# Shifted key copies by transfer, relu on ScalarE, and earlier norm rows in a decoder block on eight cores

## The chip, the cores and the metric

One Trainium2 chip, eight cores. Each core computes the output of its own 128 tokens; it reads the whole sequence and all weights by itself, and the cores exchange nothing. The metric is the device time of the slowest core in microseconds, as the median of several executions. One execution was also profiled, and its trace is of the slowest core.

## What is computed

One decoder block over x (1024 tokens, width 1024), all in float32:

```
h = layer_norm(x)
proj = h @ w_in         # hg_q, hg_f, hg_i, hg_g, fx_q, fx_k, fx_v, fx_f, gate_a, gate_b
y_a = hgrn2(...)        # gated linear recurrence, 4 heads of 128
y_b = fox(...)          # causal attention with a forget gate, 8 heads of 64
merged = sigmoid(gate_a) * (y_a @ w_a) + sigmoid(gate_b) * (y_b @ w_b)
h = layer_norm(alpha * h + merged @ w_o)
ff = square(relu(h @ w_ff1)) @ w_ff2        # width 4096
ple = sigmoid(h @ w_pg) * (p @ w_p)
out = layer_norm(alpha * h + ff + ple)
```

The attention's logits are q·k / 8 plus a difference of running sums of log-sigmoids, masked causally.

## The kernel before

Every matmul of float32 data is made from three passes over operands split in a high part (rounded to the fast type) and a low part (the rest): high·high, high·low, low·high. So every weight is loaded as it is, **ScalarE casts it into the high part** (`weights_high`), **VectorE subtracts that from the weight and leaves the low part in place** (`weights_low`), and TensorE runs the three passes (`three`, line 479). Weights come in 67 pieces of 1 MB, loaded by SP in the order in which they are used, each into a slot that an earlier piece has left (`SLOTS`); the high parts turn over in a ring of four, so a piece's cast waits until the piece four places before it has been used. Each engine's instructions are written out by hand in one order, and engines wait on each other through counting semaphores.

The stages in order of time: the layer norm of the tokens and the recurrence's inputs, then the recurrence of the core's own tokens, whose seven levels lie between matmuls of the attention's values; the attention's keys, whose weights are pieces 12 and 13 (`W["fk"]`); the attention head by head; the merge and the output product; the second layer norm; the feed-forward and the per-layer embedding's gate; the last norm.

**An attention head.** TensorE computes the scores of head h (`scores`, lines 717 to 719), then a piece of an unrelated product that fills time (`beside`), then the weighing of the values of head h - 1 (`weigh_values`, line 734), then turns the probabilities of head h (`turn_probs`, line 727). VectorE takes the maximum of the scores (line 1461), prepares the low keys of head h + 1 (`keys_low`), makes one piece of low weights (line 1161) and copies the turned probabilities out (line 1432). ScalarE computes the exponential (line 1091), the high keys of head h + 2 (`keys_high`, line 1056), in every second head a gate (`gate_out`), and one piece of high weights (line 886). With 64 channels a head fills only half of the 128 rows of the key tile; the other half of the *low* key tile holds a copy of the head's *high* keys, so that one matmul makes two of the three passes. That copy crosses from one half of the partitions to the other, and VectorE makes it in two casts of 64x512 (line 1412), beside the two subtractions of line 1413.

**The own row's norm.** The core's own tokens, normalized, still need the first norm's gain and bias as rows (`X_G0`, `X_B0`, 0.5 MB each as they are copied to all partitions). SP loads them after weight piece 19, together with the second norm's rows, and GpSimd multiplies and adds (lines 459 and 461). A weight piece is later put over `X_G0`, so SP waits for GpSimd first (line 371). The result is needed only in the second norm.

**The feed-forward's first product** goes over eight blocks of 512 columns (j = 0 to 7), two weight pieces each. For block j TensorE runs the first piece, turns the hidden block j - 1 (`turn_hidden`, line 840), and runs the second piece. VectorE makes two pieces of low weights, the low part of the turned block (line 1535), then relu (line 1547) and square (line 1548) of the finished block. ScalarE casts two pieces of high weights and the high part of the turned block (line 1124).

Of the kernel before, what the change touches and what calls it, by code (L numbers as in the profile page):

```python
# [18 lines left out]
F32 = mybir.dt.float32  # L19
# [142 lines left out]
X_G0, X_B0, X_YBH, X_YBL = A_XL, A_XL + D, A_XL + 2 * D, A_XL + 2 * D + HALF  # L162
# [6 lines left out]
X_PIECES = (X_G2, A_XL + 5 * D, X_G0, A_T + 2 * D, H_QT, A_XL + 6 * D, A_XH + 6 * D, X_SGA, A_T)  # L169


def block_kernel(nc, x, p, ln0_g, ln0_b, w_in, hg_lb, hg_norm_g, fox_fb, w_a, w_b, w_o, ln1_g, ln1_b,
                 w_ff1, w_ff2, w_pg, w_p, ln2_g, ln2_b, c_ident, c_causal, c_masks, c_sel, c_token_mask,
                 c_key_mask, out):
    with ExitStack() as ctx:
# [88 lines left out]
        q_low, q_both, k_high, k_low = sem("q_low"), sem("q_both"), sem("k_high"), sem("k_low")  # L264
        fq_out, fq_turned, fqt_ready = sem("fq_out"), sem("fq_turned"), sem("fqt_ready")
# [12 lines left out]
        hid_ready, hid_turned, hid_hi, hid_lo = (sem(n) for n in ("hid_ready", "hid_turned", "hid_hi", "hid_lo"))  # L278
# [73 lines left out]
        def _(sp):  # L352
            def load_piece(w):
# [14 lines left out]
                elif slot >= RAW_SLOTS:  # L368
                    sp.wait_ge(w_used, W["ga", 0])
                    if slot == RAW_SLOTS + 2:  # L370
                        sp.wait_ge(own_h, 1)
# [45 lines left out]
            for w in range(5, NW):  # L417
                if w == W["fk"]:

                    sp.wait_ge(s_done, NHG)  # L420
                    sp.dma_start(F(T_KMASK)[0:NFX, :], c_key_mask).then_inc(kmask_in, 16)
                load_piece(w)
                if w == W["gb", 0] + 1:

                    sp.wait_ge(w_used, W["ga", 0])
                    sp.dma_start(F(X_G0), row(ln0_g)).then_inc(rows0_in, 16)
                    sp.dma_start(F(X_B0), row(ln0_b)).then_inc(rows0_in, 16)
# [14 lines left out]
        def _(pool):  # L442
# [16 lines left out]
            nc.gpsimd.tensor_tensor(F(A_OWNH), F(A_OWNH), F(X_G0), ALU.mult).then_inc(own_scaled, 1)  # L459
            pool.wait_ge(own_scaled, 1)  # L460
            nc.gpsimd.tensor_tensor(F(A_OWNH), F(A_OWNH), F(X_B0), ALU.add).then_inc(own_h, 1)
# [3 lines left out]
        def _(pe):  # L465
# [240 lines left out]
            def scores(h):  # L706
# [4 lines left out]
                pe.wait_ge(k_low, h + 1)  # L711
                if h:
# [130 lines left out]
            for j in range(FF // HALF):  # L843
# [5 lines left out]
                own_job(bank[j % 2], W["ff1", j], 1, h1_tiles, last=False)  # L849
                if j:  # L850
                    turn_hidden(j - 1)
                pe.wait_ge(h1_lo, 2)
                own_job(bank[j % 2], W["ff1", j] + 1, 1, h1_tiles, first=False, k0=4)
# [14 lines left out]
        def _(act):  # L868
# [188 lines left out]

            for n in range(NPAIR):
                if n == NPAIR - 1:
                    act.wait_ge(w_used, W["fk"] + 2)  # L1060
                else:
                    act.wait_ge(k_done, 2 * n + 2)
                nc.scalar.copy(F(T_K + n * D), pair[n % 2][:, :]).then_inc(k_out, 1)  # L1063
# [23 lines left out]
            for h in range(NFX):  # L1087
# [5 lines left out]
                if h + 2 < NFX:  # L1093
                    keys_high(h + 2)
                if h in (2, 4, 6):
# [32 lines left out]
            for j in range(FF // HALF):  # L1128
                weights_high(35 + 2 * j)
# [512 lines left out]
```

## Time and profile before

| | us |
|---|---|
| median of 3 runs | 467.62 |
| lowest and highest | 466.67, 468.05 |
| the profiled execution, whole | 465.68 |
| its span on the slowest core (core 6) | 463.9 |
| spans of the eight cores | 459.6 to 463.9 |

| engine | busy us | share of the span |
|---|---|---|
| TensorE, matmuls | 421.7 | 91% |
| VectorE | 340.0 | 73% |
| ScalarE | 241.5 | 52% |
| GpSimd | 18.6 | 4% |

The span runs from the first to the last instruction of the core; the whole time contains what lies around it. In the trace PE is TensorE (PEld its weight loads), DVE is VectorE, ACT is ScalarE, POOL is GpSimd and SPq the transfers that SP issues. A matmul's record contains its way through the pipeline, so matmul records overlap, and the distance of starts tells more than a duration. "idle before" names the engine whose work ended a wait.

### The profile page before, as it was taken

What the parts mean: (1) busy time and instruction counts of PE and PEld (TensorE: products, weight loads), DVE (VectorE), ACT (ScalarE), POOL (GpSimd) and SP (SyncE); (2) the same over time, 40 slices, a digit from 0 to 9 for tenths busy, and PEclk for the clock granted to TensorE, in tenths of its full rate; (3) what the DMA queues carried; (4) which work ended last, traced back from release to release, by engine and by line L of the source; (5) the groups of instructions that cost most, each with busy time, mean ns of one, the idle gap of its engine ahead of it and who ended that gap; (6) DMA issues with size and microseconds to landing.
All of it is one profiled execution on the core that took longest, in us unless ns stands there. A gap on an engine that the chain in (4) does not pass through costs nothing.

```text
span 463.9 us, 5518 instructions; the slowest of 8 cores (459.6 to 463.9 us)
## 1 busy us (share of the span) xinstructions
PE 421.7 (91%) x2203; PEld 352.4 (76%) x2203; DVE 340.0 (73%) x435; ACT 241.5 (52%) x295; POOL 18.6 (4%) x16
## 2 busy tenths in 40 slices
PE   1799999998999999999999879988868999999993
PEld 1588887887889999988888768866656777788882
DVE  3887770677895481298206999977989899999865
ACT  3475660634673332257106667643755576687750
POOL 0200000420000000000000230000000000000000
PEclk9999999999999999999999999989989999999998
DMA  7986005000470600092004999874799999999501
GB/s 198 309 257 193 0 1 181 1 0 0 121 247 2 183 1 2 0 260 103 1 0 125 299 303 336 293 233 135 211 324 295 317 338 307 332 311 338 217 0 45
DMA packets 40137, 79.11 MB, mean 171 GB/s; under 512 B 3352, under 2 KB 3752, under 8 KB 40112
## 3 DMA queue, kind: packets, MB, share of 16 engines
q1 hardware_dynamic: 40112, 78.77, 55.0%
q8 instruction: 17, 0.28, 0.2%
q14 instruction: 8, 0.07, 0.0%
HBM read 78.24 MB, written 0.52 MB: 170 GB/s over the span
## 4 chain that ended last, share of the span: by engine, by line
PE 56%; DVE 31%; issue 6%; ACT 4%; DMA 2%; SPq 1%; DVEq 0%; ACTq 0%
PE pair L479 49%; DVE fast L1161 12%; DMA plain<-in_w_in 2%; DVE fast L1413 2%; DVE plain L1278 2%; DVE mx L1461 2%; DVE fast L1412 2%; PE pair L522 2%; DVE plain L1432 2%; PE pair L617 1%; DVE plain L1548 1%; DVE plain L1547 1%; DVE fast L1535 1%; PE pair L734 1%; PE pair L571 1%
## 5 line engine op out<-in xcount | busy, mean ns | idle before, releaser
L479 PE MATMUL pair<-fast 128*128 128x512 f32 (+2 forms) x1656 | 360.4, 375 | 11.9 <-DVE fast L1161 4.3
L479 PEld LDWEIGHTS pair<-fast 128*128 128x128 f32 x1656 | 287.1, 191 | 69.4 <-issue 7.5
L1161 DVE TENSOR_TENSOR fast<-plain,fast 128x2048 fp32r<-128x2048 f32 (+1 forms) x66 | 149.9, 2294 | 12.3 <-ACT fast L886 12.1
L886 ACT CAST fast<-plain 128x2048 fp32r<-128x2048 f32 (+1 forms) x66 | 125.4, 1910 | 48.9 <-PE pair L479 37.6
L920 ACT ACTIVATE plain<-pair,cols 128x128 f32<-128x128 f32 x64 | 23.2, 465 | 10.7 <-PE pair L522 10.5
L1412 DVE CAST fast<-fast 64x512 fp32r<-64x512 f32 x16 | 8.8, 551 | 23.9 <-PE pair L479 23.4
L1063 ACT COPY plain<-pair 128x1024 f32<-128x1024 f32 x4 | 4.1, 1014 | 23.3 <-PE pair L479 23.3
L734 PEld LDWEIGHTS pair<-plain 128*128 128x128 f32 x128 | 15.5, 192 | 0.7
L1266 DVE TENSOR_SCALAR plain<-plain,omlb,lb 128x1024 f32<-128x1024 f32 x4 | 3.2, 812 | 16.9 <-ACT plain L897 16.9
L734 PE MATMUL pair<-plain 128*128 128x64 f32 x128 | 15.1, 271 | 0.0
L891 ACT ACTIVATE rstd<-mv,eps 128x1 f32<-128x1 f32 x10 | 3.1, 310 | 21.2 <-DVE mv L1171 10.1
L1278 DVE TENSOR_TENSOR_SCAN plain<-ones,plain 128x128 f32<-128x128 f32 x32 | 11.6, 436 | 2.3 <-ACT plain L966 2.3
L1091 ACT ACTIVATE plain<-pair,nmx 128x1024 f32<-128x1024 f32 x8 | 8.9, 1111 | 7.6 <-DVE nmx L1462 7.6
L1313 DVE TENSOR_TENSOR plain<-plain 128x256 f32<-128x256 f32 x7 | 3.0, 422 | 12.7 <-PE pair L617 12.7
L459 POOL TENSOR_TENSOR plain<-plain 128x1024 f32<-128x1024 f32 x1 | 5.0, 5024 | 168.2 <-DMA plain<-in_ln_b 168.2
L1432 DVE COPY plain<-pair 128x1024 f32<-128x1024 f32 x8 | 9.7, 1215 | 2.5 <-PE pair L727 2.5
L1214 DVE TENSOR_TENSOR fast<-plain,fast 128x512 fp32r<-128x512 f32 x16 | 11.1, 692 | 0.6
L991 ACT ACTIVATE plain<-plain 128x512 f32<-128x512 f32 x7 | 4.4, 634 | 13.0 <-DVE plain L1314 13.0
L1413 DVE TENSOR_TENSOR fast<-plain,fast 64x512 fp32r<-64x512 f32 x16 | 11.0, 686 | 0.2
L976 ACT ACTIVATE plain<-plain 128x896 f32<-128x896 f32 x4 | 3.8, 953 | 14.0 <-DVE plain L1283 14.0
L727 PE MATMUL pair<-ident,plain 128*128 128x128 f32 x64 | 8.4, 275 | 2.5 <-ACT plain L1091 2.5
L958 ACT ACTIVATE plain<-pair 128x1024 f32<-128x1024 f32 x4 | 4.1, 1015 | 11.4 <-PE pair L479 11.4
(173 smaller groups left out, 351.3 us busy)
## 6 DMA issues: line engine op xcount, KB each, us to landing
plain<-in_w_ff SPq DMA_DIRECT2D x32, 1024.0 KB, 15.9
plain<-in_w_in SPq DMA_DIRECT2D x19, 1024.0 KB, 11.7
plain<-in_w_o SPq DMA_DIRECT2D x4, 1024.0 KB, 16.8
plain<-in_w_pg SPq DMA_DIRECT2D x4, 1024.0 KB, 15.2
plain<-in_x SPq DMA_DIRECT2D x7, 512.0 KB, 14.0
plain<-in_w_in SPq DMA_DIRECT2D x2, 1040.0 KB, 9.7
plain<-in_w_a SPq DMA_DIRECT2D x2, 1024.0 KB, 19.1
plain<-in_w_b SPq DMA_DIRECT2D x2, 1024.0 KB, 15.7
```

What stands on the lines that cost most here:

```text
L479: ins = mm(o, stationary, moving, start=first and i == 0, stop=last and i == 2)
L522: ins = turn(dst[:, k * P:(k + 1) * P], F(x_page(t) + k * P, P), ident[:, :])
L734: ins = mm(o[:, h * HD:(h + 1) * HD], F(X_PT + t * P, P), v_tile(t)[:, h * HD:(h + 1) * HD], start=t == 0, stop=t == TT - 1)
L886: nc.scalar.copy(R(w_hi_at(w), n), F(w_lo_at(w), n)).then_inc(w_hi, 1)
L920: ins = A(F(T_HT[t % 2] + k * P, P), pair[2 + t % 2][:, k * P:(k + 1) * P], ACT.Identity, scale=cols0[:, k:k + 1], bias=cols0[:, KD + k:KD ...
L1161: V.tensor_tensor(R(w_lo_at(w), cut), F(w_lo_at(w), cut), R(w_hi_at(w), cut).bitcast(F32), ALU.subtract).then_inc(w_lo_dve, 1)
L1214: V.tensor_tensor(xl, F(T_HT[t % 2] + hf * HALF, HALF), xh.bitcast(F32), ALU.subtract).then_inc(h_lo, 1)
L1278: ins = V.tensor_tensor_scan(b[:, cols], ones[:, :], b[:, cols], 0.0, ALU.mult, ALU.add)
L1412: V.tensor_copy(R(at, HALF)[head_rows(h + 1), :], R(KEYS[h % 2])[rows, cols].bitcast(F32))
L1413: ins = V.tensor_tensor(R(at, HALF)[rows, :], F(T_K + (h // 2) * D)[rows, cols], R(KEYS[h % 2])[rows, cols].bitcast(F32), ALU.subtract)
L1432: V.tensor_copy(F(X_PT), pair[2][:, :]).then_inc(pt_out, 1)
L1461: then(V.tensor_reduce(mx[:, i:i + 1], pair[1][:, :], AX.X, ALU.max))
```

## The change

1. From head 2 on, the copy of the high keys into the other half of the low key tile is made by two SBUF-to-SBUF transfers, issued by ScalarE right after its own cast of the high keys (`keys_move`); TensorE waits for them ahead of the scores. VectorE keeps the copy for heads 0 and 1 only.
2. The rows of the first norm are loaded into two pages of another region ahead of weight piece 12 (the keys' weights), not after piece 19. SP no longer waits for GpSimd; ScalarE does instead, before it writes the third pair of keys over one of these pages.
3. In the feed-forward's first product relu is done by ScalarE out of PSUM, and VectorE multiplies its result with the block in PSUM. TensorE turns block j - 1 after both pieces of block j. The low and high parts of the turned block move behind the second weight piece on VectorE and ScalarE.

```
-X_G0, X_B0, X_YBH, X_YBL = A_XL, A_XL + D, A_XL + 2 * D, A_XL + 2 * D + HALF
+X_0, X_YBH, X_YBL = A_XL, A_XL + 2 * D, A_XL + 2 * D + HALF
+T_G0, T_B0 = A_T + 2 * D, A_T + 3 * D
...
@@ sync
                     sp.wait_ge(w_used, W["ga", 0])
-                    if slot == RAW_SLOTS + 2:
-                        sp.wait_ge(own_h, 1)
...
                     sp.dma_start(F(T_KMASK)[0:NFX, :], c_key_mask).then_inc(kmask_in, 16)
+                    sp.dma_start(F(T_G0), row(ln0_g)).then_inc(rows0_in, 16)
+                    sp.dma_start(F(T_B0), row(ln0_b)).then_inc(rows0_in, 16)
                 load_piece(w)
                 if w == W["gb", 0] + 1:
 
                     sp.wait_ge(w_used, W["ga", 0])
-                    sp.dma_start(F(X_G0), row(ln0_g)).then_inc(rows0_in, 16)
-                    sp.dma_start(F(X_B0), row(ln0_b)).then_inc(rows0_in, 16)
...
@@ gpsimd
-            nc.gpsimd.tensor_tensor(F(A_OWNH), F(A_OWNH), F(X_G0), ALU.mult).then_inc(own_scaled, 1)
+            nc.gpsimd.tensor_tensor(F(A_OWNH), F(A_OWNH), F(T_G0), ALU.mult).then_inc(own_scaled, 1)
             pool.wait_ge(own_scaled, 1)
-            nc.gpsimd.tensor_tensor(F(A_OWNH), F(A_OWNH), F(X_B0), ALU.add).then_inc(own_h, 1)
+            nc.gpsimd.tensor_tensor(F(A_OWNH), F(A_OWNH), F(T_B0), ALU.add).then_inc(own_h, 1)
@@ tensor, scores(h)
                 pe.wait_ge(k_low, h + 1)
+                if h >= 2:
+                    pe.wait_ge(k_moved[h % 2], 32 * (h // 2))
@@ tensor, the first product
                 own_job(bank[j % 2], W["ff1", j], 1, h1_tiles, last=False)
+                pe.wait_ge(h1_lo, 2)
+                own_job(bank[j % 2], W["ff1", j] + 1, 1, h1_tiles, first=False, k0=4)
                 if j:
                     turn_hidden(j - 1)
-                pe.wait_ge(h1_lo, 2)
-                own_job(bank[j % 2], W["ff1", j] + 1, 1, h1_tiles, first=False, k0=4)
@@ scalar
+            def keys_move(h):
+
+                act.wait_ge(k_high, h + 1)
+                for hf, at in enumerate(KEYS_LOW[h % 2]):
+                    cols = slice(hf * HALF, (hf + 1) * HALF)
+                    act.dma_start(R(at, HALF)[head_rows(h + 1), :].bitcast(F32),
+                                  R(KEYS[h % 2])[head_rows(h), cols].bitcast(F32)).then_inc(k_moved[h % 2], 16)
...
+                if n == 2:
+                    act.wait_ge(own_h, 1)
                 nc.scalar.copy(F(T_K + n * D), pair[n % 2][:, :]).then_inc(k_out, 1)
...
                 if h + 2 < NFX:
                     keys_high(h + 2)
+                    keys_move(h + 2)
...
                 weights_high(35 + 2 * j)
+                act.wait_ge(w_used, W["ff1", j] + 2)
+                if j >= 2:
+                    act.wait_ge(hid_turned, j - 1)
+                A(F(H_HID[j % 2], HALF), bank[j % 2], ACT.Relu).then_inc(hid_relu, 1)
+                weights_high(36 + 2 * j)
                 if j:
                     hidden_high(j - 1)
-                weights_high(36 + 2 * j)
@@ vector, keys_low(h)
-                    V.tensor_copy(R(at, HALF)[head_rows(h + 1), :], R(KEYS[h % 2])[rows, cols].bitcast(F32))
+                    if h < 2:
+                        V.tensor_copy(R(at, HALF)[head_rows(h + 1), :], R(KEYS[h % 2])[rows, cols].bitcast(F32))
@@ vector, the first product
                 weights_low(35 + 2 * j)
+                dve.wait_ge(hid_relu, j + 1)
+                hid = F(H_HID[j % 2], HALF)
+                V.tensor_tensor(hid, bank[j % 2], hid, ALU.mult).then_inc(hid_ready, 1)
+                weights_low(36 + 2 * j)
                 if j:
                     hidden_low(j - 1)
-                dve.wait_ge(w_used, W["ff1", j] + 2)
-                if j >= 2:
-                    dve.wait_ge(hid_turned, j - 1)
-                hid = F(H_HID[j % 2], HALF)
-                then(V.tensor_scalar(hid, bank[j % 2], 0.0, None, ALU.max))
-                V.tensor_tensor(hid, hid, hid, ALU.mult).then_inc(hid_ready, 1)
-                weights_low(36 + 2 * j)
```

## Rows read from the trace of the kernel before

**Rows 1.** Busy time by stretch: an ordinary head, the first product's start, an ordinary eighth.

```profile
core 6: us, PE busy (x) PEld busy (x) DVE busy (x) ACT busy (x) POOL busy (x), PEclk, DMA share, GB/s
288.04:295.08 7.04, 6.67 (x44) 5.74 (x43) 6.93 (x9) 5.64 (x7) 0.00 (x0) 1.00 0.99 288
...
357.50:364.50 7.00, 7.00 (x27) 5.62 (x26) 6.27 (x6) 2.50 (x2) 0.00 (x0) 0.76 0.99 305
396.52:402.85 6.33, 6.17 (x28) 4.82 (x29) 6.29 (x6) 4.30 (x4) 0.00 (x0) 1.00 1.02 337
```

**Rows 2.** Chain that ended last, from the first product's end: start, us, what.

```profile
401.47 0.61 DVE plain L1547
402.10 0.70 DVE plain L1548
...
403.50 52.45 PE pair L479 x228
```

**Rows 3.** Group of the casted key copies: count, busy and mean, idle before.

```profile
L1412 DVE CAST fast<-fast 64x512 fp32r<-64x512 f32 x16 | 8.8, 551 | 23.9 <-PE pair L479 23.4 <-issue 0.3
```

**Rows 4.** Order of time, from the keys of head 6 to its scores.

```profile
286.12 1.03 ACT L1056 CAST fast<-plain 64x1024 fp32r<-64x1024 f32 x1
...
288.04 0.48 PE L717 MATMUL pair<-fast 128*128 128x512 f32 x1
...
289.65 3.07 PE L479 MATMUL pair<-fast 128*128 128x512 f32 x12 [0.37 <-DVE fast L1161]
...
295.08 0.47 PE L717 MATMUL pair<-fast 128*128 128x512 f32 x1
```

**Rows 5.** Order of time, heads 2 to 3 and 6 to 7.

```profile
264.75 0.48 PE L717 MATMUL pair<-fast 128*128 128x512 f32 x1
...
268.53 2.36 POOL L461 TENSOR_TENSOR plain<-plain 128x1024 f32<-128x1024 f32 x1
268.69 2.49 DVE L1412 CAST fast<-fast 64x512 fp32r<-64x512 f32 x1
...
270.47 1.90 ACT L886 CAST fast<-plain 128x2048 fp32r<-128x2048 f32 x1 [6.37 <-DMA plain<-in_w_in]
...
274.37 0.48 PE L717 MATMUL pair<-fast 128*128 128x512 f32 x1
...
304.35 0.55 PE L763 MATMUL pair<-ident,plain 128*128 128x128 f32 x3 [2.06 <-DVE plain L1449]
...
304.65 0.48 PE L717 MATMUL pair<-fast 128*128 128x512 f32 x1
```

**Rows 6.** Groups of ScalarE's casts in the first product.

```profile
L886 ACT CAST fast<-plain 128x2048 fp32r<-128x2048 f32 x18 | 34.4, 1911 | 19.7 <-PE pair L479 19.7
...
L1124 ACT CAST fast<-pair 128x512 fp32r<-128x512 f32 x7 | 4.1, 580 | 1.0 <-PE pair L840 1.0
```

**Rows 7.** Order of time in the first product, first and last turn.

```profile
346.80 8.89 DVE L1161 TENSOR_TENSOR fast<-plain,fast 128x2048 fp32r<-128x2048 f32 x4
...
357.08 0.87 PE L840 MATMUL pair<-ident,plain 128*128 128x128 f32 x4 [2.11 <-DVE plain L1548]
...
402.85 0.42 PEld L840 LDWEIGHTS pair<-ident,plain 128*128 128x128 f32 x4 [0.59 <-DVE plain L1548]
```

**Rows 8.** Transfer rate in 40 equal slices of the span (11.6 us each).

```profile
GB/s 198 309 257 193 0 1 181 1 0 0 121 247 2 183 1 2 0 260 103 1 0 125 299 303 336 293 233 135 211 324 295 317 338 307 332 311 338 217 0 45
```

**Rows 9.** Order of time: the last weight cast.

```profile
445.00 1.92 ACT L886 CAST fast<-plain 128x2048 fp32r<-128x2048 f32 x1 [0.84 <-PE pair L479]
```

**Rows 10.** SP's queue in order of time: two issues of a weight piece.

```profile
254.56 7.63 SPq L373 DMA_DIRECT2D plain<-in_w_a  x1
...
292.75 0.37 SPq L373 DMA_DIRECT2D plain<-in_w_p  x1
```

**Rows 11.** Transfers by source: count, KB each, median us from issue to landing.

```profile
plain<-in_w_ff SPq DMA_DIRECT2D x32, 1024.0 KB, 15.9
...
plain<-in_w_a SPq DMA_DIRECT2D x2, 1024.0 KB, 19.1
...
out_h<-plain SPq DMA_DIRECT2D x2, 256.0 KB, 2.0
```

More of the change, by code:

```diff
@@ L167 @@
 X_MTH, X_MTL = X_KL, X_PT
-X_PIECES = (X_G2, A_XL + 5 * D, X_G0, A_T + 2 * D, H_QT, A_XL + 6 * D, A_XH + 6 * D, X_SGA, A_T)
+X_PIECES = (X_G2, A_XL + 5 * D, X_0, A_T + 2 * D, H_QT, A_XL + 6 * D, A_XH + 6 * D, X_SGA, A_T)
 def block_kernel(nc, x, p, ln0_g, ln0_b, w_in, hg_lb, hg_norm_g, fox_fb, w_a, w_b, w_o, ln1_g, ln1_b,
@@ L264, in block_kernel @@
         q_low, q_both, k_high, k_low = sem("q_low"), sem("q_both"), sem("k_high"), sem("k_low")
+        k_moved = [sem(f"k_moved{i}") for i in range(2)]
         fq_out, fq_turned, fqt_ready = sem("fq_out"), sem("fq_turned"), sem("fqt_ready")
@@ L277, in block_kernel @@
             sem(n) for n in ("r_ready", "h1_ready", "h1_turned", "h1_hi", "h1_lo"))
-        hid_ready, hid_turned, hid_hi, hid_lo = (sem(n) for n in ("hid_ready", "hid_turned", "hid_hi", "hid_lo"))
+        hid_relu, hid_ready, hid_turned, hid_hi, hid_lo = (
+            sem(n) for n in ("hid_relu", "hid_ready", "hid_turned", "hid_hi", "hid_lo"))
         pg_sig, y_ready, stored = sem("pg_sig"), sem("y_ready"), sem("stored")
```

## The prediction

> **What bounds the kernel now.** I read the stages first: the busy time of each engine in chosen stretches [rows 1]. In an ordinary head of the attention VectorE is busy 6.93 of 7.04 us, in an ordinary eighth of the feed-forward's first product (the "ff1 loop" below) 6.29 of 6.33 us. TensorE is close behind in both, with 6.67 and 6.17. So the bound in both loops is VectorE's queue, and TensorE's own work is a floor a little under it: whatever is taken from VectorE pays only down to that floor. The reader should also see the DMA share of 0.99 and more in all these stretches; transfers have no room there.
>
> Next comes the chain that ended last [rows 2]. Through the ff1 loop it runs on VectorE, through relu (0.61) and squaring (0.70) among others; from 403.50 on it is TensorE without a break, 228 matmuls in 52.45 us, which is 0.230 us each. That is the price of a matmul when nothing is late. One weight piece is 12 of them, 2.76 us.
>
> Then the costs on VectorE by group [rows 3], one ordinary head in order of time [rows 4], and the two heads that are far from ordinary [rows 5]. From the scores of head 2 (264.75) to those of head 3 (274.37) go 9.62 us, and from head 6 (295.08) to head 7 (304.65) 9.57.
>
> **The ff1 loop.** Three things change: relu goes from VectorE to ScalarE, the squaring waits for it, and TensorE turns the previous hidden block after both pieces of the next product instead of between them.
>
> Removed from VectorE: one of its operations per eighth, 0.61 us on the chain [rows 2], so 6.33 - 0.61 = 5.72. Added to ScalarE: one 128x512 read of PSUM. No relu is in the trace; the nearest row is the 128x512 cast out of PSUM, 0.58 us [rows 6], and I take that; at the other end I allow twice that, and ScalarE, busy 4.30 of 6.33 [rows 1], would still have the time. TensorE's floor per eighth: 24 matmuls at 0.230 are 5.52, and the weight loads of the four turns take 0.42 [rows 7], together 5.94. That is more than VectorE's 5.72. ScalarE per eighth: first weight cast 1.91, ending 2.0 after piece 1; a wait until piece 2 ends at 2.76; relu 0.58, cast 1.91, hidden cast 0.58 [rows 6], ending near 5.95. It just fits in 5.94 plus the 0.1 by which it lags, and when it slips it makes it up in its wait for piece 2. So the period becomes 5.94, set by TensorE.
>
> The start of the loop is worth more. The first turn began at 357.08 after waiting 2.11 us for the squaring [rows 7], because VectorE had four weight subtractions ahead of it, and afterwards the granted clock averaged 0.76 for 7 us, part of them at 1.2 instead of 2.4 GHz [rows 1]. In the new order TensorE goes on at 354.97 (357.08 - 2.11) with the second piece of eighth 1. That piece needs the third of those four subtractions, which is over by about 353.5 (the four run from 346.80 for 8.89 [rows 7]). It ends at 357.73; the squaring of eighth 0 is done by about 356.4 (relu long before it, then VectorE after the fourth subtraction). The turn ends at 358.15. Six periods of 5.94 bring the seventh turn's end to 393.79, a piece of 2.76 follows, and the last turn starts at 396.55 instead of 402.85 [rows 7]. **Gain 6.3 us.** What hides the moved wait: a hidden block now has a whole piece more before it is turned, and its squaring is done some 2 us ahead.
>
> What is late next would be weights. From the loads' last slices [rows 8] 217 GB/s over 11.6 us are 2.5 MB, at 338 GB/s over by about 436.6, of which the last 3.1 us are norm rows (1.05 MB); the last weight cast began at 445.00 [rows 9]. So 11 us of margin shrink by 6.3 and stay positive.
>
> **The attention heads.** For heads 2 to 7 VectorE loses two casts of 0.42 each; the group's mean of 551 ns contains one of 2.49 [rows 3, 5]. VectorE's 6.93 becomes 6.1. TensorE's floor: the period from 288.04 to 295.08 less its 0.37 of waiting for VectorE's weights [rows 4] is 6.67. An ordinary head therefore gains about 0.37: head 5 to 6 that much, head 3 to 5 together (13.67 against 13.34) 0.33.
>
> Head 2 to 3 has its own cause. ScalarE stood 6.37 us on a weight piece that landed at 270.47, and the exponential of head 2 was queued behind that cast; in the same time a VectorE cast took 2.49 instead of 0.42 beside the GpSimd operation of 268.53 [rows 5]. The change takes two row loads, 1.05 MB, out from in front of that piece; at 288 GB/s [rows 1] that is 3.6 us, less 0.9 for one head's moved keys (0.26 MB) that now mix in. ScalarE resumes 2.7 us earlier, and the GpSimd work is no longer there. Gain 2.7.
>
> Head 6 to 7: the turning of the early outputs waited 2.06 for VectorE [rows 5]. VectorE reaches this scaling earlier by the two casts (0.84) and by starting the head on time instead of about 1.2 late. Gain 2.0. Sum 2.7 + 0.33 + 0.37 + 2.0 = **5.4 us**.
>
> Added: per head ScalarE waits for its own cast, then issues two transfers, each 64 rows of 2 KB, and TensorE waits for their landing. Behind these issues on ScalarE's queue stand a gate's three operations or a weight cast, and then the next exponential, for which TensorE's turns wait. An issue costs 0.37 when SP's queue has room, 7.63 when it has none [rows 10]. I take 0.37, as ScalarE's queue holds nothing else: 0.8 per head onto 5.64 busy in a head with a gate [rows 1], 6.4 of 6.67, so hidden, but barely. From issue to landing the bounds are 2.0 (the store at the end, nothing beside it) and 19.1 (weights behind a full queue) [rows 11]. Time allowed: head 6's cast ended at 287.15 and its scores began at 295.08 [rows 4], 7.9, less 0.7 for two shorter heads and 0.8 for the issues, but the cast also comes about 1 us earlier in its head: 7.4. The transfer's queue is its own, so I put it nearer the store, 4 to 6 us, hidden.
>
> **The norm rows.** The two loads and the two GpSimd operations go to about 150 us, where TensorE runs without waiting and the next weight pieces have tens of us. The GpSimd operation that stretched a cast by 2.07 [rows 5] may now stretch a VectorE operation of the recurrence; I take 0.4, bounds 0 and two such stretches with some 1.5 of cover each, 1.2. SP's wait for the own row goes; nothing was short of that piece.
>
> **Sum.** 6.3 + 5.4 - 0.4 = 11.3. From the profiled execution's 465.68 (a span of 463.9 and 1.8 around it) that gives 454.4; the runs' median is 1.94 higher, so 467.62 - 11.3 = **456.3**.
>
> **Rivals.** *An issue on ScalarE is held by SP's.* SP's issue of 7.63 us shows an issue waiting for room [rows 10]. If only one queue can be served at a time, ScalarE's two issues each wait for the SP issue in progress, some 3.1 us per 1 MB piece at 337 GB/s [rows 1], half of one at the first and all of one at the second: 5 us per head, of which about 2 are idle time of ScalarE, so each affected exponential is 3 late. Two such heads (2 and 3, while the queue is full) eat the 5.4 and 0.6 more: 462.3; four would give 468.3. For it: the issue from 254.56 to 262.19 lies right where head 2's keys would be sent. Against: no other queue appears in the trace, so nothing there shows sharing. By the Trainium skill (Perfetto Trace Analysis, "DMA Instruction — HWDGE") the issuing engines share one descriptor generator, locked until all descriptors of a transfer are out, and the time waiting for that lock is inside the issue's span; on that rule this rival would be the forecast, at 462.3. No run before the change can show it.
>
> *The moved keys land too late*, the rival on the slower side. Above 7.4 us each further us costs one per two heads, three over heads 3, 5 and 7. All gain is gone at 7.4 + 11.3/3 = 11.2; 12 us gives 470, 15.9 as for the feed-forward weights [rows 11] gives 482. For it: DMA 0.99 busy. Against: the long landings are waits in SP's own queue. The Trainium skill (DMA: Bandwidth & Descriptors, "Queues, rings and completion order") has each DMA engine take turns between queues packet by packet, which would keep a small transfer short; the trace has only one data queue and can't confirm it.
>
> *ScalarE becomes the ff1 bound* and the steady periods stay at 6.33: five times 0.39 are lost, 458.3. Against it stands its own wait for piece 2.
>
> **How the numbers follow.** Forecast 0.55, within 453.5 to 458.5; held issues 0.25; late keys 0.08; ScalarE bound 0.07; something else 0.05. The range 453 to 464 leaves out the late keys, the worst of the held issues and a little below, about 0.18. A difference under 0.3% (1.4 us) can't be told from none here. Faster takes the forecast, the ScalarE case and most of the held issues: 0.88; same 0.03; slower 0.09.
>
> **What would show it.** Right: ff1 turns 5.9 us apart with no wait before the first and a clock near 1.00 there; no relu on VectorE; heads 6.7 apart; scores of head 3 about 2.7 earlier within the loop; ScalarE's transfer issues under 0.5 us, landings under 7. Wrong: issues of several us on ScalarE with late exponentials, TensorE waiting for a transfer ahead of the scores, weights arriving after their casts could start in the second product, or TensorE waiting for the recurrence's levels near 160 us.

## The result, and the profile after

Median 461.81 us (458.48 to 462.90, 4 executions) against 467.28 for the kernel before beside it (4 executions): ratio 0.989, interval 0.986 to 0.992, **5.5 us less**. The forecast was 456.3, 11.3 less; the measurement lies inside the range of 453 to 464, but fewer than half of the microseconds came. The profiled execution took 458.48; its slowest core is now core 3. In two of the three groups of runs further down most executions, of the kernel before too, had pairs of cores at a granted clock near 0.94 from the ff1 loop on, so there I compare stages, and the mean spans of cores granted 0.975 or more with twice the standard error.

The cores of that execution; columns: span, mean granted clock.

```profile
core 3: 456.7 us, clock 0.982
core 4: 450.6 us, clock 0.989
...
core 7: 456.1 us, clock 0.985
```

Before, the first and the last core lay 4.3 us apart. Now core 4 is 6.1 us ahead of core 3, and the metric takes the slowest.

To see in which stage the time went I read from the traces, for each core, when the scores of heads 0 and 7 begin (the first of their matmuls), when the second turn of the normalised rows ahead of the ff1 loop begins, when the last hidden block is turned, and the end. Means over the eight cores, in us:

| kernel | to head 0 | head 0 to 7 | to the second turn | ff1 loop to its last turn | to the end | span |
|---|---|---|---|---|---|---|
| before | 251.27 | 53.62 | 38.51 | 57.13 | 61.06 | 461.60 |
| after | 253.59 | 47.95 | 38.19 | 52.96 | 60.99 | 453.68 |
| difference | +2.32 | -5.67 | -0.32 | -4.17 | -0.07 | -7.92 |
| forecast | +0.4 | -5.4 | 0 | -6.3 | 0 | -11.3 |

The heads gave the sum that was forecast. The ff1 loop gave 2.1 less. Ahead of the heads, in the recurrence, 2.3 are lost instead of 0.4. And the mean core gains 7.9 where the timed runs gain 5.5.

**The recurrence.** Before, no matmul of a level waited there, on any core: in the levels between 157 and 167 us VectorE was through with its part 0.92 to 0.95 us before TensorE came to it, on all eight. This margin is called the cover below. Core 6 of before, VectorE's last operation and TensorE's next one:

```profile
157.34 0.45 DVE L1329 COPY_PREDICATED plain<-levels,pair 128x256 f32<-128x256 uint8 x1
...
158.71 1.00 PE L617 MATMUL pair<-plain 128*128 128x64 f32 x8
```

After, core 3, the GpSimd operations first, then VectorE, then TensorE:

```profile
153.19 2.37 POOL L460 TENSOR_TENSOR plain<-plain 128x1024 f32<-128x1024 f32 x1 [59.44 <-DMA plain<-in_ln_b]
155.65 2.44 POOL L462 TENSOR_TENSOR plain<-plain 128x1024 f32<-128x1024 f32 x1
...
154.51 1.33 DVE L1331 TENSOR_TENSOR plain<-plain 128x256 f32<-128x256 f32 x1 [2.35 <-PE pair L618]
155.77 2.60 DVE L1332 TENSOR_TENSOR plain<-plain 128x256 f32<-128x256 f32 x1
...
154.28 3.11 PE L480 MATMUL pair<-fast 128*128 128x256 f32 x24
159.54 1.08 PE L618 MATMUL pair<-plain 128*128 128x64 f32 x8 [2.15 <-DVE plain L1347]
160.42 4.64 PE L480 MATMUL pair<-fast 128*128 128x256 f32 x24
```

Read the ends. The first GpSimd operation ends at 155.56, the stretched VectorE one at 155.84; the second pair ends at 158.09 and 158.37. Both times VectorE is through 0.28 us after GpSimd. The next level then waits 2.15 us, and the matmuls behind it take 4.64 instead of 3.11, as the granted clock fell. The same core, windows around it (busy time of each engine, then PEclk, the granted clock):

```profile
156.00:160.00 4.00, 1.85 (x16) 1.67 (x15) 3.39 (x4) 1.59 (x4) 2.09 (x1) 1.00 0.66 214
160.00:163.00 3.00, 3.00 (x19) 3.00 (x19) 1.78 (x5) 2.01 (x2) 0.00 (x0) 0.61 0.00 0
```

A mean of 0.61 lies between the levels of 1.2 and 2.4 GHz, after a stretch in which TensorE had been busy 1.85 of 4 us. The wait is there on all eight cores, 1.24 to 2.50 us, mean 1.66; the 4.64 on two of them, cores 3 and 7, which are the two slowest.

**The heads.** Core 3: ScalarE's transfers (ACTq) and its cast, then what TensorE waited for, then the landing of the transfers in us.

```profile
266.82 1.10 ACTq L1066 DMA_DIRECT2D fast<-fast  x2
270.66 1.91 ACT L889 CAST fast<-plain 128x2048 fp32r<-128x2048 f32 x1 [3.87 <-DMA plain<-in_w_in]
...
269.01 0.47 PE L720 MATMUL pair<-fast 128*128 128x512 f32 x1 [1.59 <-DMA fast<-fast]
275.37 0.48 PE L720 MATMUL pair<-fast 128*128 128x512 f32 x1
283.42 0.47 PE L720 MATMUL pair<-fast 128*128 128x512 f32 x1 [1.37 <-DMA fast<-fast]
...
303.85 0.55 PE L766 MATMUL pair<-ident,plain 128*128 128x128 f32 x3 [0.58 <-DVE plain L1468]
...
DMA to landing us min/median/max: 5.7/6.4/8.9
```

Of [rows 5], head 2 to 3 takes 6.36 (269.01 to 275.37) instead of 9.62, the 6.37 wait for the weight piece is 3.87, and the 2.06 in front of head 7 is 0.58. New are the waits for the moved keys, 1.59 and 1.37 in front of heads 2 and 4. Over the eight cores head 2 waits on five (0.44 to 1.86), head 5 on all (0.15 to 0.68), heads 3 and 4 on one each.

**The ff1 loop**, TensorE's turns (L843) and pieces, core 3:

```profile
343.10 13.71 PE L480 MATMUL pair<-fast 128*128 128x512 f32 x48
356.65 0.60 PE L843 MATMUL pair<-ident,plain 128*128 128x128 f32 x4
...
362.61 0.60 PE L843 MATMUL pair<-ident,plain 128*128 128x128 f32 x4
...
395.70 0.60 PE L843 MATMUL pair<-ident,plain 128*128 128x128 f32 x4
```

No turn waits; turns are 5.95 to 5.99 us apart (5.96 from 356.65 to 362.61). The group of ScalarE's relu (busy, mean ns, idle before), and the first and a late stretch of the loop, which answers to [rows 1]:

```profile
L1147 ACT ACTIVATE plain<-pair 128x512 f32<-128x512 f32 x8 | 4.8, 599 | 6.4 <-PE pair L480 6.4
...
343.40:350.20 6.80, 6.80 (x21) 5.32 (x20) 6.09 (x4) 3.95 (x3) 0.00 (x0) 0.63 1.01 356
...
392.00:398.00 6.00, 6.00 (x32) 4.92 (x31) 5.74 (x6) 4.93 (x5) 0.00 (x0) 1.00 1.01 336
```

TensorE is busy throughout. The loop starts at a granted 0.63 and later runs at 1.00. The low start is not new: on core 5 of before the clock was 0.50 from 344 to 348 us.

### The profile page after: what moved, and what is told of

It is laid out like the page before. It is cut to its first block, busy times and chain, and to the rows that moved or that the text cites. A ratio compares the mean times of both kernels' runs of the same rounds, so it can differ in the third digit from the quotient of the medians.

```text
span 456.7 us, 5524 instructions; the slowest of 8 cores (450.6 to 456.7 us)
## 1 busy us (share of the span) xinstructions
PE 418.8 (92%) x2203; PEld 351.9 (77%) x2203; DVE 330.7 (72%) x415; ACT 245.4 (54%) x303; POOL 16.1 (4%) x16
## 3 DMA queue, kind: packets, MB, share of 16 engines
q1 hardware_dynamic: 40112, 78.77, 55.2%
## 4 chain that ended last, share of the span: by engine, by line
PE 66%; DVE 17%; DMA 8%; ACT 4%; issue 2%; SPq 1%; ACTq 0%; DVEq 0%
PE pair L480 57%; DMA plain<-in_w_in 7%; DVE fast L1179 6%; DVE plain L1296 2%; DMA fast<-fast 2%; PE pair L737 2%; PE pair L618 1%; PE pair L523 1%; PE pair L843 1%; PE pair L572 1%; DVE plain L1301 1%; DVE plain L1205 1%; ACT plain L979 1%; ACT fast L889 1%; DVE plain L1195 1%
## 5 line engine op out<-in xcount | busy, mean ns | idle before, releaser
L1431 DVE CAST fast<-fast 64x512 fp32r<-64x512 f32 x4 | 1.7, 423 | 23.4 <-PE pair L480 23.4
L1296 DVE TENSOR_TENSOR_SCAN plain<-ones,plain 128x128 f32<-128x128 f32 x32 | 11.6, 435 | 2.3 <-ACT plain L969 2.3
L1480 DVE TENSOR_REDUCE mx<-pair 128x1 f32<-128x1024 f32 x8 | 9.8, 1220 | 3.4 <-PE pair L722 3.4
L979 ACT ACTIVATE plain<-plain 128x896 f32<-128x896 f32 x4 | 3.8, 954 | 14.1 <-DVE plain L1301 14.1
L720 PE MATMUL pair<-fast 128*128 128x512 f32 x16 | 6.9, 429 | 3.1 <-DMA fast<-fast 3.0
```

Source lines behind the costliest of these rows:

```text
L979: A(F(T_KD[i], OWN * P), F(T_KD[i], OWN * P), ACT.Exp).then_inc(kd_exp, 1)
L1296: ins = V.tensor_tensor_scan(b[:, cols], ones[:, :], b[:, cols], 0.0, ALU.mult, ALU.add)
L1480: then(V.tensor_reduce(mx[:, i:i + 1], pair[1][:, :], AX.X, ALU.max))
```

## The experiments

### Each part alone, and GpSimd held back

Four kernels beside 23 executions of before (median 467.27). `only_keys`, `only_rows` and `only_relu` are before plus part 1, 2 or 3 of the change. `gpsimd_late` is after with one line more:

```
             pool.wait_ge(rows0_in, 32)
+            pool.wait_ge(emb_lo, 1)
             nc.gpsimd.tensor_tensor(F(A_OWNH), F(A_OWNH), F(T_G0), ALU.mult).then_inc(own_scaled, 1)
```

> The changed kernel with one wait more: GpSimd begins the own row's multiplication only when the low embedding is ready (about 223 us), where VectorE stands idle for 23 us, instead of amid the recurrence's levels. Theory 1 (the two GpSimd operations hold up VectorE's two-input operations, TensorE waits 1.2 to 2.5 us for a level, and where the wait is over 2 us the clock drops for one group of 24 matmuls and costs 1.5 more): no wait ahead of the level matmuls, the first scores begin about 2.5 us earlier on the mean core and 3.7 on the two slowest, median about 458.5. Theory 2 (the missing microseconds sit in weights that land late in the second product): TensorE's wait goes, the loads are asked for earlier and come no earlier, median unchanged near 461.5.

> The kernel before with the feed-forward part alone: relu on ScalarE, the turn after both pieces. Theory 1: that part gives what the two traces show for it, 5.3 to 6.3 us, median 461 to 462. Theory 2 (weights land late once the loop is faster): under 4 us, and ScalarE waits for feed-forward weights.

> The kernel before with the transferred key copies alone, norm rows loaded and used where they were. Theory 1: the weight piece that held up ScalarE at head 2 still comes late, later by the moved bytes, so only the later heads gain: 0.7 at heads 3 to 6, 2.0 at head 6 to 7, less 1 to 3 us of waiting for landings of 8 us and more at heads 2 and 4; gain 0 to 2, median 465.5 to 467. Rival (the casts on VectorE were the heads' bound as such): gain 4 or more, median 463 or less.

> The kernel before with the earlier norm rows alone, key copies and relu on VectorE. Theory 1: the collision in the levels costs 1.2 to 4 us per core, the earlier landing of the late weight piece and the absence of GpSimd work among the heads give 2.5 to 3: median within 1.5 of the kernel before, TensorE's wait of 1 to 2.5 us for a level is there, and the wait of ScalarE at head 2 is about 3 us shorter. Rival (the rows moved out of the way are pure gain): median 464.5 or less.

| kernel | median | ratio, interval | to head 0 | head 0 to 7 | ff1 loop | mean span |
|---|---|---|---|---|---|---|
| gpsimd_late | 458.08 | 0.979 (0.976 to 0.983) | 251.58 | 48.81 | 52.65 | 452.24 |
| only_relu | 463.76 | 0.992 (0.990 to 0.995) | 251.72 | 53.84 | 53.06 | 458.75 |
| only_keys | 466.01 | 0.999 (0.996 to 1.001) | 251.97 | 53.21 | 57.07 | 461.45 |
| only_rows | 468.37 | 1.001 (0.998 to 1.004) | 255.95 | 50.65 | 57.27 | 463.95 |

A stage that an edit leaves alone still differs by up to 0.7 from one profiled execution to the next (the time to head 0 in `only_keys`).

`gpsimd_late` gains 9.7 us over before, 4.6 (by the ratios) more than the change itself, with the same loads, transfers and relu. The whole came as expected (458.08 for 458.5). Its first scores are back at 251.58, 2.0 earlier where 2.5 was expected. GpSimd now runs at 223 us, ahead of the attention, and the level is as it was; core 3, GpSimd, VectorE, TensorE:

```profile
223.49 2.40 POOL L461 TENSOR_TENSOR plain<-plain 128x1024 f32<-128x1024 f32 x1 [128.28 <-DVE embl L1421]
...
155.98 0.43 DVE L1332 TENSOR_TENSOR plain<-plain 128x256 f32<-128x256 f32 x1 [2.35 <-PE pair L619]
...
158.70 1.00 PE L619 MATMUL pair<-plain 128*128 128x64 f32 x8
```

`only_rows` shows both halves of part 2 at once: the heads gain 2.97 (2.7 was forecast for the weight piece that lands earlier), and the first scores come 4.68 later, 4.0 of it within the levels. The median is within 1.5 of before, as expected; the waits, 1.25 to 3.40, reach further than the expected 2.5. On its core 0 both VectorE operations are caught almost whole:

```profile
154.58 2.40 POOL L460 TENSOR_TENSOR plain<-plain 128x1024 f32<-128x1024 f32 x1 [60.66 <-DMA plain<-in_ln_b]
157.06 2.41 POOL L462 TENSOR_TENSOR plain<-plain 128x1024 f32<-128x1024 f32 x1
...
154.64 2.62 DVE L1324 TENSOR_TENSOR plain<-plain 128x256 f32<-128x256 f32 x1 [2.35 <-PE pair L618]
157.19 2.56 DVE L1325 TENSOR_TENSOR plain<-plain 128x256 f32<-128x256 f32 x1
...
160.92 1.94 PE L618 MATMUL pair<-plain 128*128 128x64 f32 x8 [3.40 <-DVE plain L1340]
162.62 5.41 PE L480 MATMUL pair<-fast 128*128 128x256 f32 x24
```

`only_keys` wins almost nothing: 1.3 by the medians, not clear of the noise, where 0 to 2 was expected. The row loads still stand ahead of the weight piece, so ScalarE waits as before, and the keys of head 2 land late besides; core 0, TensorE and ScalarE:

```profile
269.26 0.76 PE L721 MATMUL pair<-fast 128*128 128x512 f32 x1 [2.53 <-DMA fast<-fast]
...
275.42 1.90 ACT L890 CAST fast<-plain 128x2048 fp32r<-128x2048 f32 x1 [8.77 <-DMA plain<-in_w_in]
```

So parts 1 and 2 need each other for the heads' 5.7. `only_relu` takes 4.07 off the loop, 3.6 off the whole. So its Theory 1 (5.3 to 6.3) missed. Theory 2 has its size, under 4, and half of its sign: on six of the eight cores ScalarE waits for feed-forward weights, 1.2 to 8.6 us in all. But that costs nothing: from the last turn to the end it takes 61.09, before 61.06. What was wrong is the time that the loop was measured against (see below).

### How much GpSimd work it takes

`one_early`: the multiplication stays beside the recurrence, the addition is held back (after it, `pool.wait_ge(emb_lo, 1)` stands ahead of the second operation).

> The changed kernel with only the second of GpSimd's two operations held back to the attention; the first stays beside the recurrence. Theory (each GpSimd operation stretches the VectorE operation that meets it, and a level has little cover): one operation costs half or somewhat less of the two, so the first scores of head 0 start 0.3 to 1.2 us later than with both held back (251.6) and the whole is 0.5 to 2.5 us above it. Rival (any GpSimd work there costs the whole of it, since the pause alone brings the lower granted clock): as with both early, 2.3 us later.

Core 3:

```profile
154.31 2.38 POOL L460 TENSOR_TENSOR plain<-plain 128x1024 f32<-128x1024 f32 x1 [60.12 <-DMA plain<-in_ln_b]
...
154.96 2.02 DVE L1332 TENSOR_TENSOR plain<-plain 128x256 f32<-128x256 f32 x1 [2.35 <-PE pair L619]
...
158.48 1.08 PE L619 MATMUL pair<-plain 128*128 128x64 f32 x8 [0.65 <-DVE plain L1348]
159.37 3.12 PE L481 MATMUL pair<-fast 128*128 128x256 f32 x24
```

Waits of the level over the eight cores: none with both held back, 0 to 1.26 with one early (mean 0.64), 1.24 to 2.50 with both (mean 1.66). Head 0 begins at 252.05, against 251.58 and 251.34 with both held back (the latter `gpsimd_late_again`, of the same group) and 253.59 with both early: +0.5 to +0.7 and +2.0 to +2.3. No core shows the slow group of matmuls. The whole is at a ratio of 0.987 (0.984 to 0.990) to before, against 0.985 (0.981 to 0.988) with both held back, a difference that these runs can't tell from none. In the stage the theory holds, and the rival, in which any GpSimd work costs the whole, falls.

Three cores, core 3 here and in the kernel after and core 0 of `only_rows`, also give the rule of this stage. Stretch is what the VectorE operations took beyond 0.42 each: 1.60 here, 3.09 (0.91 and 2.18) in the kernel after, 4.34 (2.20 and 2.14) in `only_rows`. Waits: 0.65, 2.15, 3.40. The difference is 0.95, 0.94 and 0.94: **a level has 0.95 us of cover, once, and everything above it reaches TensorE.** It is the margin read above from the kernel before. The other cores of the three kernels agree. On 17 of the 24 the difference is 0.94 to 0.97. On four the two GpSimd operations met two different levels, and the second, with a stretch of 0.46 to 0.48, stayed within its own level's cover. On the last three, all of `one_early`, the stretch (0, 0.42 and 0.78) was under the cover, and nothing waited.

### Relu and the order of turns apart

Both on top of `gpsimd_late`. `relu_on_vector` takes relu back to VectorE and keeps the new order of turns:

```
-                A(F(H_HID[j % 2], HALF), bank[j % 2], ACT.Relu).then_inc(hid_relu, 1)
...
-                V.tensor_tensor(hid, bank[j % 2], hid, ALU.mult).then_inc(hid_ready, 1)
+                then(V.tensor_scalar(hid, bank[j % 2], 0.0, None, ALU.max))
+                V.tensor_tensor(hid, hid, hid, ALU.mult).then_inc(hid_ready, 1)
```

> The changed kernel with GpSimd's first operation held back to the attention, and with relu back on VectorE, while the new order of turns stays. Theory (two separate gains in the ff1 loop: the turn order takes away the wait before the first turn, the moved relu takes the period from 6.33 to 5.95): the periods go back to about 6.3, the first turn still waits for nothing, so the loop from the second turn of the hidden block to its last turn takes 2.3 to 2.7 us more than with relu on ScalarE (about 55.2 against 52.65), and the whole about 460.5 against 458.1. Rival (the turn order alone makes the gain, since a hidden block now has a piece more before it is turned, so VectorE's 6.3 is absorbed): the loop stays within 0.5 us of 52.65, the whole at 458. Second rival (the moved relu is all of it): the loop is at 57, the whole at 462.

`relu_old_order` keeps relu on ScalarE and turns the hidden block between the two pieces again:

```
                 own_job(bank[j % 2], W["ff1", j], 1, h1_tiles, last=False)
+                if j:
+                    turn_hidden(j - 1)
                 pe.wait_ge(h1_lo, 2)
                 own_job(bank[j % 2], W["ff1", j] + 1, 1, h1_tiles, first=False, k0=4)
-                if j:
-                    turn_hidden(j - 1)
```

> The changed kernel with GpSimd's first operation held back to the attention, and with the hidden block turned between the two pieces again, as before the change, while relu stays on ScalarE. Theory (relu's move shortens the periods, and the new order of turns is what removes the wait ahead of the first turn): the first turn waits 1.4 to 2.1 us for the squaring again, the later periods are 5.95, and from the second turn of the normalised rows to the last turn of the hidden block it takes 54.0 to 54.7 us, against 52.65 with the new order and 56.95 before; the whole 1.4 to 2.1 us above the kernel with the new order. Rival (the relu on ScalarE alone makes the whole gain): 52.65, and no difference in the whole.

The time from the scores of head 7 to the last turn of the hidden block, on cores granted 0.975 or more: 94.4 to 94.6 with the new order alone (six cores), 91.8 and 91.9 with relu's move alone (two cores), 90.85 with both, 95.64 before (95.1 to 95.2 on six of the eight cores). With the new order alone five of the six cores lose another 1.4 to 2.8 after the last turn, where the other kernels need 61.0. Its mean span is 456.6 (74 core spans of 14 executions, 0.5) against 462.1 (87 of 17, 0.4) for before: 5.5 less, where `gpsimd_late` has 10.8 less than its own runs of before (452.3 against 463.1). (The medians are 468.09 and 475.41. The ratio on record is 1.002, 0.999 to 1.005; it sets executions with cores near 0.94 against four of before without any.)

Core 4 of `relu_on_vector` shows what happens, TensorE and then two windows:

```profile
388.81 0.66 PE L844 MATMUL pair<-ident,plain 128*128 128x128 f32 x4 [0.17 <-DVE plain L1562]
389.22 3.01 PE L481 MATMUL pair<-fast 128*128 128x512 f32 x12
395.14 1.12 PE L844 MATMUL pair<-ident,plain 128*128 128x128 f32 x4 [2.90 <-DVE plain L1562]
...
384.00:391.00 7.00, 6.83 (x33) 5.35 (x32) 6.96 (x7) 5.28 (x5) 0.00 (x0) 1.00 1.02 304
391.00:398.00 7.00, 4.10 (x15) 3.16 (x14) 6.96 (x7) 2.60 (x3) 0.00 (x0) 0.76 1.03 338
```

VectorE is busy 6.96 of 7.00 us, its period is still 6.32 (squarings at 388.06 and 394.39), and TensorE catches up with it. The wait that the new order removes ahead of the first turn stands ahead of the last one, 2.90 us, with a lower clock behind it. **The order of turns only postpones a debt that relu's move has to cancel.** The other way round the gain is nearly whole; core 5 of `relu_old_order`:

```profile
352.45 0.66 PE L844 MATMUL pair<-ident,plain 128*128 128x128 f32 x4 [1.36 <-DVE plain L1563]
...
358.46 0.60 PE L844 MATMUL pair<-ident,plain 128*128 128x128 f32 x4
```

One wait of 1.36 at the start, then periods of 6.0. The expectation for `relu_on_vector` missed: the loop took 56.3 (the six cores), not 55.2, nearer to the second rival's 57. In the mean span it loses 5.3 to `gpsimd_late`, where 2.4 was expected and 4 by that rival. That for `relu_old_order` was half right: 53.67, between its 54.0 and the rival's 52.65. Against the 95.15 of most cores before, relu's move is worth 3.3 and the order 1.0 on top of it, while the order alone, with what it loses after the last turn, is worth less than nothing. By the ratio `relu_old_order` is at 0.984 (0.980 to 0.987) of before. In the mean span the 1.0 does not show: 10.1 less than before (24 spans, 0.8), the kernels of that group with the new order 10 to 11 less (only 2 and 6 spans).

### The moved keys and the weight queue

On top of `gpsimd_late`: `one_transfer` sends the keys of heads 2, 4 and 6 in one transfer of 64 rows by 4 KB, `second_rows_late` loads the second norm's rows after the gates' and output weights, `one_and_rows` does both.

```
+                if h % 2 == 0:
+                    act.dma_start(R(X_KL)[head_rows(h + 1), :].bitcast(F32),
+                                  R(KEYS[0])[head_rows(h), :].bitcast(F32)).then_inc(k_moved[0], 16)
+                    return
...
-                if w == W["gb", 0] + 1:
+                if w == W["p"]:
                     sp.dma_start(F(X_G1), row(ln1_g[0, :])).then_inc(rows1_in, 16)
```

> The changed kernel with GpSimd's first operation held back to the attention, and for heads 2, 4 and 6 the two transfers of 64 rows by 2 KB made into one of 64 rows by 4 KB. Theory (each transfer waits its own turn behind the weight packets already queued, and ScalarE's second issue comes late): landing of the even heads falls from 6.4 to 5 to 6 us, TensorE's waits before the scores of heads 2 and 4 (1.6 and 1.4 us on the slowest core) mostly go, and the whole is 1 to 1.5 us below 458.1. Rival (the landing is set by the bytes that must go through beside the weights): landing and waits as before within 0.5 us, the whole at 458.

> The changed kernel with GpSimd's first operation held back to the attention, and with the other two norm rows (1.05 MB in all) loaded later in SP's queue, after the gates' and output weights instead of ahead of them. Theory (ScalarE's remaining wait of 3.9 us for a weight piece ahead of head 2 is that queue's backlog): the piece lands about 3 us earlier, ScalarE's wait for it mostly goes, head 2 to 3 takes up to 1 us less, the whole 0.5 to 1 us below 458.1 and steadier between cores. Rival (the wait at head 2 is TensorE's own for the moved keys, and ScalarE's is hidden behind it): no change, 458.

> Both of the two edits before together: one transfer for each even head, and the other two norm rows loaded later. Theory (both waits are real and apart): their gains add up, 1.5 to 2.5 us below 458.1, so 455.5 to 456.5. Rival (one hides behind the other): no better than the better of the two alone.

Landing (min, median, max): core 4 of `gpsimd_late`, then core 5 of `one_transfer`, its whole transfers and its halves.

```profile
DMA to landing us min/median/max: 5.6/6.7/7.9
```

```profile
DMA to landing us min/median/max: 6.4/6.4/7.2
...
DMA to landing us min/median/max: 5.8/6.3/7.3
```

256 KB land in the time of 128 KB on this core. On the others the whole transfers have medians of 6.3 to 7.5, the halves of 6.2 to 6.7. Twice the bytes in one issue land at most 1.3 us later, and one issue less does not make them land earlier. So the first theory falls, and of its rival the part that nothing changes holds, but not its reason. `second_rows_late` does remove ScalarE's wait for the weight piece (in core 5 the cast follows the transfers with nothing but the 1.23 that stand behind every pair), and head 2 to 3 takes 6.38 to 6.83 on all cores, mean 6.47 against 7.01. Core 5 of it, ScalarE:

```profile
263.21 1.10 ACTq L1067 DMA_DIRECT2D fast<-fast  x2
264.41 1.91 ACT L890 CAST fast<-plain 128x2048 fp32r<-128x2048 f32 x1 [1.23 <-issue]
```

In the span little is left of it: heads 0 to 7 take 48.0 instead of 48.8, as head 6 to 7 grows from 7.5 to 8.2. Mean spans below before: `one_transfer` 11.0 (42 spans), `second_rows_late` 10.1 (38), `one_and_rows` 11.3 (34), each to about 0.7, against 10.8 for `gpsimd_late`: no difference that these runs can tell, and none of the expected gains shows.

> The changed kernel with both of GpSimd's operations held back to the attention, once more, as the reference of this group: 0.979 of the kernel before, first scores of head 0 near 251.6.

> GpSimd's operations held back to the attention, one transfer for each even head and the other two norm rows loaded later, once more, beside the kernel with only the first of the three. Theory (the waits of heads 2 and 4 were the queue's backlog): 1.0 to 2.0 us below that kernel. Rival (the landing of some 6.5 us stays whatever is sent, so nothing is won): within 0.5 us of it.

Run side by side, they had ratios of 0.985 (0.981 to 0.988) and 0.983 (0.979 to 0.987) to before: no difference again, so the rival holds; 0.979 did not come a second time. `gpsimd_late`, one line, beats the kernel before in both groups. Against the change itself it was not run side by side: there it rests on the first group (0.979 against 0.989, each to its own runs of before), on the mean span of 452.3 against 455.0, and on the 2.0 that the first scores come earlier.

## Why the prediction was off by half

Of the 5.8 us that are missing, 1.9 are the recurrence on the mean core and 2.1 the ff1 loop, less 0.7 that other stages gave beyond the forecast; 2.4 lie between the mean core of the profiled execution and the slowest cores of the timed ones.

**The step that failed: the collision of GpSimd and VectorE, taken at 0.4 us with an upper bound of 1.2.** The mechanism and its place were named ("TensorE waiting for the recurrence's levels near 160 us"), the size was not. The bound was made of a stretch of 2.07 less a cover of some 1.5, twice. Measured: the two operations meet two neighbouring VectorE operations of one level, which has 0.95 of cover in all, so the bound should have been 2 x 2.2 - 0.95 = 3.4, which cores 0 and 5 of `only_rows` reached. The low clock behind the wait, for which the prediction had no term, adds 1.5 on two cores of the kernel after and 1.0 to 2.3 on six of `only_rows`. The wait alone does not tell when, and the 2 us that I expected for `gpsimd_late` as the border are none: behind 1.90 on core 4 of after it did not come, behind 1.81 on core 7 of `only_rows` it did. The cover was open to reading in the kernel before (157.79 to 158.71 on core 6), but was estimated.

The Trainium skill (SBUF — State Buffer, "SBUF: two separate sides") says that VectorE and GpSimd share one pair of ports as an exclusive lock, which a VectorE operation with two SBUF inputs needs against a GpSimd operation that reads SBUF, and that whichever starts first has it for its whole instruction while the other blocks. The traces agree: in after, `one_early` and `only_rows` 37 VectorE operations were stretched, all with two SBUF inputs, and each ended 0.28 to 0.29 us after the GpSimd operation. Ten that had started when the GpSimd operation did, and two that started in its last 0.15 us, kept their 0.42. Read so, the price of a meeting is what is left of GpSimd's 2.4 us. The cast of [rows 5] already shows it: it ended at 271.18, GpSimd at 270.89.

**Second, the metric.** In the four timed executions after, the slowest core's span is 459.5 on average and the mean of all cores 455.0, 4.4 apart; before it was 465.4 against 463.2, 2.2 apart (18 executions of the first group). The collision falls on each core at another moment, and the metric takes the worst. Held back, 452.3 and 455.5, the gap is 3.2. So the collision takes 2.7 from the mean span and 1.2 more by the gap, 3.9 of span, where the timed ratios have 4.6 (each known to about 1.5). Why 3.2 and not 2.2 remain is not settled; the waits for the moved keys, up to 3.72 on core 1 of `gpsimd_late`, fall on the cores unequally too.

**Third, the ff1 loop: 4.2 and not 6.3.** The end of the step was right: the first turn waits for nothing, the turns are 5.95 to 5.99 apart instead of the forecast 5.94, and it takes 39.04 from the first turn to the last against 38.8. What was wrong was the time it was subtracted from. I read the loop on core 6, 58.42 long; on the other seven cores it took 56.94 to 56.96. On core 5 of before the first turn waits 1.30, not 2.11, the matmuls behind it take 5.76, not 7.29, and then VectorE's 6.33 rules:

```profile
356.11 0.66 PE L840 MATMUL pair<-ident,plain 128*128 128x128 f32 x4 [1.30 <-DVE plain L1548]
356.53 5.76 PE L479 MATMUL pair<-fast 128*128 128x512 f32 x24
362.44 0.66 PE L840 MATMUL pair<-ident,plain 128*128 128x128 f32 x4 [0.15 <-DVE plain L1548]
```

So 1.5 us of the gain forecast for that core belonged to its low clock [rows 1], 1.3 against the mean. Another 0.6 is the way to the first turn (13.92, 13.30 forecast), and it too comes from core 6. On both cores the first turn of before begins 12.65 us behind the second turn of the normalised rows; core 6 waited 2.11 of them, core 5 1.30. The forecast's working, with core 5's wait, gives 12.65 - 1.30 + 2.76 = 14.1 to the first turn, and 4.0 of gain in all, for 4.2 measured. The last 0.2 are the periods. Relu's 0.60 on ScalarE against 0.58 taken was right, and ScalarE never became the bound, so that rival is out.

**The heads: 5.7 against 5.4**, a sum that fits in part by luck. On the mean core head 6 to 7 gives 2.1 (2.0 forecast), head 5 to 6 0.6 (0.37), heads 3 to 5 0.1 (0.33) and head 2 to 3 2.2 (2.7); the other 0.7 come ahead of head 2, where nothing was forecast. The weight piece has the forecast size (2.97 in `only_rows`), though half of it shows ahead of head 2. The landing, put at 4 to 6 and hidden up to 7.4, was 5.7 to 8.9 on core 3 and 5.6 to 9.2 over all cores. So TensorE waits, and not ahead of heads 3, 5 and 7, as the prediction had it, but mostly ahead of 2 and 5. The rival of late keys was thus real but small: 1.6 us of such waits on the mean core.

**Held issues** did not happen in this trace to any size that counts. SP, core 3 of after, beside ScalarE's two issues of 266.82:

```profile
260.24 7.58 SPq L374 DMA_DIRECT2D plain<-in_w_b  x2
```

ScalarE's took 0.47 to 0.60 each (0.37 was taken). Over the eight cores the 43 that lie within an SP issue of over 3 us have a median of 0.51 and at most 1.06, the other 53 a median of 0.59. The Trainium skill (Perfetto Trace Analysis, "DMA Instruction — HWDGE") has a descriptor generator that is shared and locked for one transfer until its descriptors are out; if that lock lasted as long as SP's issue, it would have held ScalarE's for microseconds, and the measurement decides against that reading. Each pair costs ScalarE 1.2 us instead of 0.8, hidden. In the other traces single pairs take up to 2.92 us.

With GpSimd out of the way (`gpsimd_late`) 9.7 are measured where the other terms had 11.7. By stages the loop gives 4.5 of its 6.3 there, the heads 4.8 of their 5.4.

## What to carry to other kernels

An operation moved to an idle engine at an idle time is not free: look at which operation of another engine it meets, read the cover of that very place from the trace, and give what the longer operations can add beyond that cover as the upper bound. Read a gain on several cores before subtracting it, since the slowest core's profile is the one most likely to hold a rare event. When a wait is removed by reordering, ask whether the engine it waited for has become faster; if not, the wait returns at the end of the loop.

## What the hardware showed that I had not expected

A VectorE operation with two SBUF inputs that begins during a GpSimd one ends 0.28 us after it, however long that takes (1.33, 2.02, 2.56, 2.60, 2.62 us instead of 0.42). A transfer of 128 KB within SBUF takes some 6.4 us to land beside weight loads at a DMA share of 1.0, and 256 KB little longer, where the store at the end needed 2.0 with nothing beside it [rows 11]. ScalarE stood idle for 1.2 us around each pair of issues, 0.6 per transfer, whose own records are 0.47 to 0.60.
